# The causal mask of diagonal attention blocks: a GpSimd selection on the probabilities in place of TensorE mask matmuls on the scores

## The edit

The mask matmuls and their tile are gone. On a diagonal block GpSimd waits for the exponential and writes zeros over the probabilities whose key lies behind the query (first 128 columns, both heads in one instruction), in place in pb; the value matmul of a diagonal block waits for GpSimd instead of ScalarE. The selection stands in GpSimd's program at the block's score step, and, like each of GpSimd's arithmetic instructions, waits for the one before (`alone`).

```diff
@@ tensor_program, "score"
-                n, c0, diag = TT - n0, Qi * TT + n0, kj >= 4 * Qi
+                n, c0 = TT - n0, Qi * TT + n0
...
-                if diag:
-                    e.wait_ge(s.const, 0)
                 for hi in range(2):
                     m = mm(ps[:, b + hi, 0:n], lhsT=kT[hc][hi][0:70, kj * 128:kj * 128 + 128], rhs=qT[hc][hi][0:70, c0:c0 + n],
-                           start=True, stop=not diag)
-                    if diag:
-                        m = mm(ps[:, b + hi, 0:128], lhsT=ident_bf[:, :], rhs=negmask_bf[:, :], start=False, stop=True)
+                           start=True, stop=True)
@@ tensor_program, "value"
-                e.wait_ge(s.prob, (l, hc, Qi, kj))
+                if kj >= 4 * Qi:
+                    e.wait_ge(s.masked, (l, hc, Qi, kj))
+                else:
+                    e.wait_ge(s.prob, (l, hc, Qi, kj))
@@ vector_program, "consts"
-                copy(negmask_bf[:, :], ctmp[:, C_NEG:C_NEG + 128])
@@ gpsimd_program
+            elif k == "score" and st[4] >= 4 * st[3]:
+                u = st[1:]
+                p_ = pb[pbr.got[u][0]]
+                e.wait_ge(s.prob, u)
+                alone(s.masked, u)
+                h.affine_select(out=p_[:, :, 0:128], in_=p_[:, :, 0:128], pattern=[[0, 2], [1, 128]], compare_op=ALU.is_ge, fill=0.0, base=0,
+                                channel_multiplier=-1).then_inc(s.masked.sem, s.masked.up(u))
```

More of the change, by code:

```diff
@@ L22 @@
 NV = VPL * DEPTH + 8
-C_ID, C_U, C_INV, C_NEG, NCST = 0, 128, 256, 288, 416
+C_ID, C_U, C_INV, NCST = 0, 128, 256, 288
 NWS = 7
@@ L62 @@
     matmul = activation = tensor_tensor = scalar_tensor_tensor = tensor_scalar = nothing
-    tensor_copy = reciprocal = memset = dma_start = tensor_tensor_scan = then_inc = nothing
+    tensor_copy = reciprocal = memset = affine_select = dma_start = tensor_tensor_scan = then_inc = nothing
 class Ring:
@@ L113, in __init__ @@
         self.x, self.xpn, self.hid = s("x"), s("xpn"), s("hid")
+        self.masked = s("masked")
         self.ginit, self.gsum, self.gpool = s("ginit"), s("gsum"), s("gpool")
@@ L211, in build @@
     ident_bf = new("ident_bf", [128, 128], BF16)
-    negmask_bf = new("negmask_bf", [128, 128], BF16)
     cinv = new("cinv", [128, 32], F32)
@@ L1700, in host_consts @@
                 (1.0 / np.minimum(t + 1, w)).astype(np.float32)[None, :]
-    cst[:, C_NEG:C_NEG + 128] = np.where(k[:, None] > k[None, :], -30000.0, 0.0).astype(np.float32)
     return cst
```

## The computation

```python
def forgetting_attention(q, k, v, logf):          # 8 heads of 64, S = 2048
    F = jnp.cumsum(logf, axis=1).transpose(0, 2, 1)
    for i in range(S // Q_BLOCK):                 # Q_BLOCK = 128
        q0, kend = i * Q_BLOCK, (i + 1) * Q_BLOCK
        s = jnp.einsum('bqhd,bkhd->bhqk', q[:, q0:kend], k[:, :kend]) * scale
        s = s + F[:, :, q0:kend, None] - F[:, :, None, :kend]
        mask = (q0 + jnp.arange(Q_BLOCK))[:, None] >= jnp.arange(kend)[None, :]
        s = jnp.where(mask, s, NEG)
        p = jax.nn.softmax(s, axis=-1)
        outs.append(jnp.einsum('bhqk,bkhd->bqhd', p, v[:, :kend]))
```

## The kernel as it stood

| | before |
|---|---|
| time, median of 3 runs | 2638.85 us (2476.68 to 2768.84) |
| profiled execution, its time | 2483.77 us |
| its span, slowest core | 2482.2 us |
| TensorE matmul (PE) busy | 2327.3 us, 94% |
| VectorE (DVE) busy | 1174.0 us, 47% |
| ScalarE (ACT) busy | 939.9 us, 38% |
| GpSimd (POOL) busy | 261.3 us, 11% |
| chain of waits that ended last | PE 81%, DVE 6%, ACT 5%, issue 4%, POOL 1% |

### One profiled run, no edit

One profiled execution on the slowest core, in us unless ns is written; L12 is line 12 of the kernel. 1 busy time (PEld: TensorE's weight loads), 2 busy tenths in 40 slices (PEclk: granted clock), 3 DMA queues, 4 the chain that ended last, 5 costly groups with the idle time before them and its releaser, 6 DMA issues.

```text
span 2482.2 us, 39405 instructions; the slowest of 8 cores (2470.6 to 2482.2 us)
## 1 busy us (share of the span) xinstructions
PE 2327.3 (94%) x13976; PEld 1158.9 (47%) x13976; DVE 1174.0 (47%) x1863; ACT 939.9 (38%) x1422; POOL 261.3 (11%) x282
## 2 busy tenths in 40 slices
PE   5898899999988999999998889999998999999998
PEld 2465564444433444444445546544443344444444
DVE  4545454444445534343564544544443464443346
ACT  4576572223433302111336757422243431203023
POOL 3200210001100001000021012000110000100000
PEclk9788999999999999999999999999999999999999
DMA  8400375324610237322422005733364004653003
GB/s 182 71 2 11 35 82 127 40 35 60 97 14 1 26 43 88 40 30 47 90 65 36 10 2 67 148 34 35 43 89 72 1 1 51 66 62 35 1 15 122
DMA packets 168893, 128.95 MB, mean 52 GB/s; under 512 B 6272, under 2 KB 141824, under 8 KB 168704
## 3 DMA queue, kind: packets, MB, share of 16 engines
q0 software_dynamic: 139680, 80.92, 28.6%
q1 hardware_dynamic: 29024, 45.51, 6.3%
HBM read 190.14 MB, written 16.78 MB: 83 GB/s over the span
## 4 chain that ended last, share of the span: by engine, by line
PE 81%; DVE 6%; ACT 5%; issue 4%; POOL 1%; DMA 1%; DVEq 0%; ACTq 0%; SPq 0%; POOLq 0%
PE ps L1098 18%; PE ps L1086 17%; PE ps L1009 13%; PE ps L1018 4%; PE ps L921 4%; PE ps L1026 4%; PE ps L1073 4%; PE ps L891 3%; PE ps L1054 3%; PE ps L938 2%; ACT T L1123 2%; PE ps L896 1%; PE ps L879 1%; PE ps L971 1%; ACT pb L1172 1%
## 5 line engine op out<-in xcount | busy, mean ns | idle before, releaser
L1086 PE MATMUL ps<-A,wsl 128*128 128x512 bf16 x1792 | 392.9, 379 | 0.0
L1009 PE MATMUL ps<-A,wsl 128*128 128x512 bf16 x1536 | 343.5, 380 | 0.0
L1250 ACT ACTIVATE T<-ps 128x512 f32<-128x512 f32 x192 | 114.7, 597 | 597.2 <-PE ps L1086 596.3
L1098 PE MATMUL ps<-hid,wsl 128*128 128x512 bf16 x1536 | 332.5, 379 | 0.0
L1172 ACT ACTIVATE pb<-ps 128x1024 bf16<-128x1024 f32 (+1 forms) x320 | 282.0, 895 | 126.4 <-PE ps L921 82.1
L1476 DVE TENSOR_TENSOR x<-ps,x 128x512 f32<-128x512 f32 (+2 forms) x272 | 179.1, 660 | 233.3 <-PE ps L1098 233.2
L1086 PEld LDWEIGHTS ps<-A,wsl 128*128 128x128 bf16 x1792 | 175.2, 98 | 209.5 <-issue 0.3
L1009 PEld LDWEIGHTS ps<-A,wsl 128*128 128x128 bf16 x1536 | 150.7, 98 | 181.9 <-issue 1.9
L1470 DVE TENSOR_TENSOR hid<-T 128x512 bf16<-128x512 f32 x192 | 132.9, 692 | 216.3 <-ACT T L1250 216.3
L1098 PEld LDWEIGHTS ps<-hid,wsl 128*128 128x128 bf16 x1536 | 150.3, 98 | 181.2
L1437 DVE SCALAR_TENSOR_TENSOR T<-T,ps 128x512 f32<-128x512 f32 x128 | 85.2, 686 | 220.2 <-PE ps L1018 220.2
(11 more groups left out here) (154 smaller groups left out, 2690.3 us busy)
## 6 DMA issues: line engine op xcount, KB each, us to landing
wsl<-w_ff POOLq DMA_DIRECT2D x52, 512.0 KB, 7.5
x<-xT SPq DMA_DIRECT2D x64, 256.0 KB, 10.4
wsl<-w_in POOLq DMA_DIRECT2D x30, 512.0 KB, 9.2
wsl<-w_xkv POOLq DMA_DIRECT2D x16, 512.0 KB, 7.2
xsave<-x SPq DMA_DIRECT2D x32, 256.0 KB, 3.8
x<-xsave SPq DMA_DIRECT2D x32, 256.0 KB, 9.5
wsq<-w_qkv POOLq DMA_DIRECT2D x24, 256.0 KB, 8.2
wcr<-w_ff POOLq DMA_DIRECT2D x12, 512.0 KB, 15.2
```

The source lines that it names most:

```text
L1009: m = mm(ps[:, b, :], lhsT=w[:, dc, j % 2 * 128:j % 2 * 128 + 128], rhs=A[:, dc, cols(t)], start=dc == 0, stop=dc == 7)
L1086: m = mm(ps[:, b, :], lhsT=w[:, dc, jj * 128:jj * 128 + 128], rhs=A[:, dc, cols(t)], start=dc == 0, stop=dc == 7)
L1098: m = mm(ps[:, b, 0:tw], lhsT=w[:, kc, j % 2 * 128:j % 2 * 128 + 128], rhs=hid[:, kc, t * TT + c0:t * TT + c0 + tw], start=kc == 0, stop=k ...
```

## Timing with the edit

The edit cost 1.2% of the run time.

| | before | after |
|---|---|---|
| median | 2559.72 us (2476.68 to 2768.84, 4 runs) | 2508.28 us (2506.47 to 2510.12, 4 runs) |
| ratio after / before | | 1.012 (95% interval 1.0095 to 1.0144) |
| profiled execution, its time | 2483.77 us | 2508.48 us |
| span, slowest core | 2482.2 us (core 5) | 2506.9 us (core 3) |

The kernel became slower by 1.2%, about 30 us.

A forecast was written before the change was run, and what follows sets the result against it. TensorE, busy 94% of the span, was taken to set the pace. From 2483.77 us, -12 (matmuls) + 10 + 3 (selections) came to about nothing; with a little left from the projections' slack, 2477 us, range 2458 to 2500.

The forecast's parts named there:

- a slack that was not worked out: Projections between attention blocks: their slack may leave a little gain beyond a sum of about nothing; no size given.
- Gain of the mask matmuls: Two matmuls on each of 128 diagonal blocks: 256 x 0.06 = 15 us of TensorE, counted as 12 us.
- Selections held in GpSimd's order: Selections queued behind GpSimd's pooling additions, 1.15 us each, up to three in a row: some 3 us more.
- Latency at the ends of the head pairs: Blocks with no projection left to hide a selection: value matmuls some 0.4 us later, 24 x 0.4 = 10 us.
- The selection's own time: Each GpSimd selection on a diagonal block: estimated 0.4 to 0.6 us, some 0.6 with the signal.
- most selections are hidden: Where projections run between blocks, the value matmul starts over 3 us after its exponential ends, hiding the selection.
- the way named as the strongest to the slower side: Selections of 1 us or more, GpSimd held by weight loads and pooling sums: over 50 us, 2535 us; over 2% slower 0.10.

## Afterwards

### Why the prediction was wrong

**The main cause.** The kernel lost 30 us because value matmuls wait for selections that come late, and because dropping the mask matmuls, which was to gain 12 us, made TensorE's clock fall and cost time instead. Timed alone against the kernel before: with the selections added and the mask matmuls kept it took 25 us more (2502.3 us, ratio 1.0101); with the changed kernel's selections moved to a scratch tile, so that no value waits for them, it took 2485.3 us, 23 us less than the changed kernel's 2508.3; with the mask matmuls taken out and nothing in their place 2486.4 us, where the kernel before took 2477.7.

| | no selection | selections waited for |
|---|---|---|
| mask matmuls kept | 2477.7 us (before) | 2502.3 us (1.0101) |
| no mask matmuls | 2486.4 us (1.0035) | 2508.3 us (after, 1.012) |

The sum had -12 us for the matmuls and +13 us for the selections (10 at the ends of the head pairs, 3 behind pooling sums). Measured alone they are about +9 and +25 us. The forecast of 2477 us was, besides, 7 us below the profiled 2483.77 us that it counts from, for a slack that was not worked out.

**Gain of the mask matmuls: the step that failed first.** The prediction took 0.06 us off TensorE for each of 256 matmuls and counted 12 us of gain. The price was read rightly from the distance of the starts, but not what TensorE does with the time: it waits for other engines, and its clock falls. Where ScalarE sets the pace, eight of them were worth 0.24 us in all (the last query tile of the first head pair takes 14.71 us with them and 14.47 us without, both at the full clock). Where the clock held, the attention of a layer was hardly shorter without the matmuls (263.2 us in the mean, against 264.6 us before, cores 4 and 5 of layer 0 left out).

Where the clock fell, more than that gain was lost. It is seen in the tile just named, which has no projections between its blocks. There the clock stood at 0.50, the 1.2 GHz level, for 16 us and more on end, with score matmuls 1.29 us apart where they had been 0.92 to 0.94 us apart at the full clock, the 2.4 GHz level. The tile then took 18.88 us, 4.4 us more, and the attention of that layer 4 to 5 us more. Three cores of the kernel with neither matmuls nor selections had such a stretch in both layers and took 2482.2 to 2484.9 us; the five that had it in one layer took 2475.5 to 2479.7 us. The slowest core sets the time. The four kernels without mask matmuls show such a stretch (12 us or longer at half clock there) on 40 of 64 counts of a core and a layer, the four with them on none of 64; of these four one had no selections, two had some and one all of them. So the matmuls kept the clock from staying down, in a place where they cost little.

The Trainium skill, in "TensorE: Matmul & The Clock Gate" under "What's actually happening", says that the clock gate goes by how busy TensorE has recently been. The trace agrees in that the stretch came only where TensorE had lost work; the busy time of the profile doesn't show it, for that is 16.00 of 16 us at the half clock, and the clock rose only when the projections came back.

**Selections held in GpSimd's order: the term that was mis-sized.** The prediction gave 3 us to selections queued behind pooling sums. In the trace of the changed kernel TensorE waits 20.3 us for selections: 10.6 us in two stalls, one in each layer, behind five fills (7.9 us in a row) that the sum didn't have at all, 5.1 us behind pooling sums, 4.6 us elsewhere. With the fills moved six pieces later the waits fell to 9.5 us and the time to 2502.0 us. The fills alone don't make the stall. When only the two blocks behind them had a selection, with the mask matmuls kept, no such wait came and the kernel stood at 1.0016 of before: the fills then ran from 109.61 to 117.53 us, ahead of the selections. In the changed kernel the selection of the block before ended at 116.59 and only then let the fills begin, so the next two blocks' selections came at 124.74. GpSimd had been an engine that ran ahead; a step in the middle of the attention's chain ties its whole program to the attention's pace.

**Latency at the ends of the head pairs: over-sized.** The prediction gave 10 us to 24 blocks with nothing to hide a selection of 0.4 us. By its own figures the delay is 0.2 us: a selection of 0.6 us behind an exponential that ends at 304.0 us is done at 304.6, and the value matmul started at 304.40. The trace shows 0.22 and 0.18 us at that place, and the 13 waits that stand behind no fill and no sum, 0.18 to 0.74 us long, make 4.6 us. With selections on 60 blocks without such work ahead, mask matmuls kept, the kernel took 1.0022 of before, about 5 us.

**The clock behind the waits: missing.** With the selections added and the mask matmuls kept, the waits were 17.0 us on core 3 and the granted clock of its two attention stretches fell from 0.96 to 0.94 and from 0.97 to 0.95. That is 292 x 0.02 + 288 x 0.02 = 12 us of clock time, an estimate on the high side of its cost, and with the waits it covers the 22.5 us that this core's span grew (2474.9 to 2497.4 us). The clock can also take a mended wait back. With the fills moved, 10.8 us of waits went and 6 us of time came back: the long stretch at half clock, which the changed kernel has on seven cores in layer 0 and on none in layer 1, was now there on six and on all eight. In layer 1 the attention of core 3 took 276.5 us instead of 276.9, although its stall of 5.3 us was gone.

**What held.** The selection's own time was estimated at 0.4 to 0.6 us and is 0.41 us (median), and most selections are hidden: value matmuls waited 19 times for the 128 on core 3. Of the way named as the strongest to the slower side, one half happened: GpSimd was held up in its order, but by fills and pooling sums and at a few blocks, and no selection took 1 us (the longest on core 3 took 0.92).

**What stays open.** Why the half clock comes on some cores and in some layers and not on others was not settled. In the kernel with neither matmuls nor selections, core 3 waited 0.64 us for ScalarE at the start of this tile in both layers, and the clock fell in layer 1 and held in layer 0. Nor is it shown why the matmuls, where the clock held, were worth little more than 1 us in a layer and not the 6 that were counted. The time with neither of the two rests on a single execution, though its eight cores agree with those of the run whose selections nobody waited for (means of 2479.7 and 2479.0 us).

### What to carry to other kernels

Before a step of a tight chain goes to an engine that looks idle, list what stands ahead of it in that engine's program, and what its own waits will hold back there: 13% busy did not keep 8 us of fills out of the way, and they got in the way because the new step held them. Work taken off the engine that sets the pace is worth its time only where that engine was the one to wait for; where another sets the pace, TensorE can pay it back with a lower clock, as it did here with 4 to 5 us a layer. To judge such a change, run its two halves apart (the work removed, the work added, the wait alone): here the half that was to bring the gain brought none.

### What the runs showed of the hardware

- A selection on 128 partitions by 256 elements of bf16, in place, takes GpSimd 0.41 us, against 0.72 us for its addition of two f32 tiles of the same size. VectorE does that addition in 0.49 us. The Trainium skill, "GPSIMD Engine Reference", section "4.1 Engine selection", has GpSimd about twice as slow as VectorE on two-input work; here it is 1.5 times.
- TensorE stayed at the half clock for 16 us while it is shown busy for all of it, with pairs of score matmuls of 512 columns and eight value matmuls of 65 columns by turns (mask matmuls and selections both left out, core 3, layer 1). In 8 us of it TensorE is shown busy for 8.00 us; the same work at the full clock, in layer 0 of that core, is shown busy for 7.13 of 8 us. More busy time in the profile can be the sign of a slower clock.
